# Banded attention moved between the query projections, with the bias, the sign and the maximum in one instruction

## The diff under test

The stage becomes a list of steps. The projections are cut into 48 chunks, the values are projected with the tokens on the partitions (so they need no transposes), and from chunk 17 on the scores, transposes and value products of one block each stand behind a chunk: `S` of a block, `T` two chunks later, `PV` at least three later. The last head pair's blocks stand between the tiles of the output projection. One VectorE instruction per head adds the bias, changes the sign and takes the minimum (the negated maximum) with the sink; the bias of a head pair is laid out ahead by GpSimd. The weights are transposed unscaled; the inverse sums are spread over 64 columns, turned by 4 transposes per head pair, and multiplied onto the output of the pair. The two halves of a pair alternate in the value product.

The diff, cut to its core (most removed lines stand in the kernel above):

```diff
@@ -366,14 +366,14 @@
             for k in range(whole):
                 if k % 2 == 0:
                     t.wait_ge(*c.at("wlo", self.unit(h, k)))
-                if h == 0:
-                    if between:
-                        between(t, k)
-                    t.wait_ge(*c.at(*ready(k)))
                 if not self.kind and (h, k) == (1, 12):
                     for i in range(4):
                         self.turn_t(t, i, 0)
                 for i in range(4):
+                    if h == 0 and between:
+                        between(t, k, i)
+                    if h == i == 0:
+                        t.wait_ge(*c.at(*ready(k)))
                     self.tile_t(t, h, k, i, xh, xl)
         for i in range(4):
             for k in range(K - 2 * LAST, K):
...
@@ -1116,176 +1119,308 @@
...
+    def bank(self, p):
+        return p if p < 4 else p % 2
+
+    def order(self):
+        place = {}
+
+        def put(chunk, turn, *steps):
+            place.setdefault(chunk, []).extend((turn, step) for step in steps)
+
+        for m in range(28):
+            s = m + (17 if m < 8 else 20)
+            put(s, 3, ("S", m))
+            put(s + 2, 2, ("T", m))
+            put(max(s + 3, 25 if m < 4 else 27), 1, ("PV", m))
+            if m % 4 == 3:
+                put(s + 1, 4, ("es", m // 4))
+                put(s + 2, 4, ("er", m // 4))
+                put(max(s + 3, 25), 4, ("rt", m // 4))
+                put(max(s + 3, 25), 5, ("o", m // 4))
+        put(self.chunks, 0, ("store", 0))
+        put(self.chunks, 6, ("S", 28), ("ahead", 14))
+        self.steps = []
+        for p, name in enumerate(self.slots):
+            n = 8 if name == "v" else 4
+            for q in range(n):
+                self.steps.append(("mm", p, q))
+                if q == n - 1:
+                    self.steps.append(("evac", p))
+                self.steps += [x for _, x in sorted(place.pop(self.first[p] + q, []), key=lambda x: x[0])]
+        for chunk in sorted(place):
+            self.steps += [x for _, x in sorted(place[chunk], key=lambda x: x[0])]
+        self.late = {(1, 0): [("store", 1), ("S", 29)], (1, 1): [("T", 28)], (1, 2): [("store", 2), ("ahead", 15)], (2, 0): [("S", 30)], (2, 1): [("T", 29)],
+                     (2, 2): [("store", 3)], (3, 0): [("S", 31)], (3, 1): [("T", 30)], (3, 2): [("store", 4), ("es", 7), ("ahead", 16)], (4, 1): [("T", 31)],
+                     (4, 2): [("er", 7)], (4, 3): [("store", 5)], (5, 0): [("PV", 28), ("PV", 29)], (5, 1): [("rt", 7), ("store", 6)],
+                     (5, 2): [("PV", 30), ("PV", 31)], (5, 3): [("o", 7), ("store", 7), ("ahead", 17)]}
+
...
+    def held(self, b):
+
+        return (2, 3) if b < 7 else (4, 5)
+
     def tensor(self, t):
+        for step in self.steps:
+            self.step_t(t, *step)
+
+    def between(self, t, k, i):
+
+        if (k, i) == (0, 2):
+            t.wait_ge(*self.c.at("wo", 6))
+        if (k, i) == (0, 3):
+            t.wait_ge(*self.c.at("wrr", 6))
+        for step in self.late.get((k, i), ()):
+            self.step_t(t, *step)
...
+            for i in range(4):
+                sl = slice(i * P, i * P + P)
+                o = c.bank(i // 2)[:, 2 * P * (i % 2):2 * P * (i % 2) + 2 * P]
+                t.matmul(o, c.xh[:, q, sl], wh, start=q == 0 and i % 2 == 0, stop=False)
+                t.matmul(o, c.xh[:, q, sl], wl, start=False, stop=False)
+                ins = t.matmul(o, c.xl[:, q, sl], wh, start=False, stop=q == KD - 1 and i % 2 == 1)
...
+        elif kind == "S":
+            m, = a
+            x, i = divmod(m, 4)
+            j0, j1 = self.near(i)
+            if m == 0:
+                for p in (0, 1):
+                    t.wait_ge(*at("wev", p))
+            if i == 0:
+                t.wait_ge(*at("wev", x + 2 if x < 2 else x + 3))
+            if m:
+                t.wait_ge(*at("wmax", m - 1, 1))
+            for g in range(2):
+                d = slice(64 * g, 64 * g + 64)
+                ins = t.matmul(c.bank(4 + g)[:, 0:(j1 - j0 + 1) * P], self.q[d, x, i * P:(i + 1) * P],
+                               self.k[d, x // 4, j0 * P:(j1 + 1) * P], start=True, stop=True)
+            ins.then_inc(*up("wqk", m))
+        elif kind == "T":
+            m, = a
+            j0, j1 = self.near(m % 4)
+            if m:
+                t.wait_ge(*at("wpt", m - 1))
+            for g in range(2):
+                t.wait_ge(*at("wexp", m, g))
+                for j in range(j1 - j0 + 1):
+                    ins = t.transpose(c.bank(6 + g)[:, j * P:(j + 1) * P], self.pp[m % 3][:, g, j * P:(j + 1) * P], c.ident)
+            ins.then_inc(*up("wturn", m))
+        elif kind == "PV":
+            m, = a
+            x, i = divmod(m, 4)
+            j0, j1 = self.near(i)
+            b = c.bank(self.held(x)[0])
+            t.wait_ge(*at("wpt", m))
+            if m == 0:
+                t.wait_ge(*at("wev", 4, 1))
+            if i == 0:
+                t.wait_ge(*(at("wo", x - 1) if 0 < x < 7 else at("wev", 2) if x == 0 else at("wmax", 31, 1)))
+            for j in range(j0, j1 + 1):
                 for g in range(2):
...
+                    v0 = (x // 4) * P + 64 * g
+                    ins = t.matmul(b[64 * g:64 * g + 64, i * P:(i + 1) * P], self.vt[:, j, v0:v0 + 64],
+                                   self.pt[m % 6][:, g, (j - j0) * P:(j - j0 + 1) * P], start=j == j0, stop=j == j1)
+            ins.then_inc(*up("wpv", m))
+        elif kind == "rt":
+            x, = a
+            b = c.bank(self.held(x)[1])
+            t.wait_ge(*at("wrs", x))
+            t.wait_ge(*(at("wrr", x - 1) if 0 < x < 7 else at("wev", 3) if x == 0 else at("wmax", 31, 1)))
+            for i in range(4):
+                ins = t.transpose(b[:, i * P:(i + 1) * P], self.rs[:, i * P:(i + 1) * P], c.ident)
+            ins.then_inc(*up("wrt", x))
...
+                    a.wait_ge(*at("wturn", m - 3))
                 for g in range(2):
-                    a.activation(p[:, g, 0:w], s[:, g, 0:w], EXP, bias=sm[:, g:g + 1], accum_out=sm[:, 2 + g:3 + g]).then_inc(*up("wexp", n, g))
-                a.wait_ge(*at("wmax", n, "es"))
-                a.activation(sm[:, 4:6], sm[:, 4:6], EXP).then_inc(*up("wexp", n))
-            if 0 <= m - 4:
-                n = m - 4
-                x, i = self.blocks[n]
-                if i == 3:
-                    a.wait_ge(*at("wpv", n))
...
+                a.wait_ge(*at("wturn", m))
+                if m >= 6:
+                    a.wait_ge(*at("wpv", m - 6))
+                a.activation(self.pt[m % 6][:, :, 0:w], c.ps[:, 6:8, 0:w], COPY).then_inc(*up("wpt", m))
...
+                if x >= 2:
+                    a.wait_ge(*at("wo", x - 2))
+                a.activation(c.tmp[x % 2], c.bank(self.held(x)[1]), COPY).then_inc(*up("wrr", x))
...
+            elif kind == "S":
+                m, = y
+                x, i = divmod(m, 4)
...
+                w, d0 = (j1 - j0 + 1) * P, (j0 - i + 1) * P
...
                 for g in range(2):
...
+                    if m >= 2:
+                        v.wait_ge(*at("wexp", m - 2, g))
+                    v.tensor_tensor_reduce(out=self.sx[m % 2][:, g, 0:w], in0=c.bank(4 + g)[:, 0:w], in1=self.bias[:, 2 * (x % 2) + g, d0:d0 + w], scale=-1.0,
+                                           scalar=self.nsink[:, 2 * x + g:2 * x + g + 1], op0=ADD, op1=MIN,
+                                           accum_out=self.top[:, x % 2, i, g:g + 1]).then_inc(*up("wmax", m, g))
+            elif kind == "es":
+                x, = y
+                v.wait_ge(*at("wmax", 4 * x + 3, 1))
+                if x >= 2:
+                    v.wait_ge(*at("winv", x - 2, "sum"))
+                v.tensor_tensor(self.es[:, x % 2, :, :], self.top[:, x % 2, :, :], over(c.col(V_SINK + 2 * x, 2), 4), ADD).then_inc(*up("wes", x))
+            elif kind == "er":
+                x, = y
+                r = self.sums[:, x % 2, :, :]
+                v.wait_ge(*at("wex", x))
+                v.wait_ge(*at("wexp", 4 * x + 3, 1))
+                v.tensor_tensor(r, r, self.es[:, x % 2, :, :], ADD).then_inc(*up("winv", x, "sum"))
+                v.wait_ge(*at("winv", x, "sum"))
+                v.reciprocal(r, r).then_inc(*up("winv", x))
+            elif kind == "o":
+                x, = y
+                v.wait_ge(*at("wpv", 4 * x + 3))
+                v.wait_ge(*at("wrr", x))
+                v.tensor_tensor(self.res[:, x, :], c.bank(self.held(x)[0]), c.tmp[x % 2], MULT).then_inc(*up("wo", x))
...
+        g.wait_ge(*at("wtb"))
+        for x in range(2):
+            self.slopes(g, x)
+        for kind, *y in self.all():
+            if kind == "er":
+                x, = y
+                g.wait_ge(*at("winv", x))
+                if x:
+                    g.wait_ge(*at("wrt", x - 1))
+                g.tensor_copy(blocks(self.rs[:, :], 64), along(self.sums[:, x % 2, :, :].rearrange("p i g -> p (i g)"), 64)).then_inc(*up("wrs", x))
+                if x < 6:
```

(198 more changed lines are left out.)

41 lines of the change are left out of this document (3 added, 38 removed).

## What the kernel has to compute

```python
q = p[..., :nq].reshape(B, nb, BLOCK, N_KV_HEADS, GROUP, HEAD_DIM)
...
s = jnp.einsum('bnqkgd,bnskd->bnkgqs', q, kw).astype(jnp.float32) * (HEAD_DIM ** -0.5)
...
s = s - slopes[:, :, None, None] * dist
s = jnp.where(valid[None, :, None, None], s, MASK_VALUE)
m = jnp.maximum(jnp.max(s, axis=-1, keepdims=True), sink_l)
pe = jnp.exp(s - m)
attn = pe / (jnp.sum(pe, axis=-1, keepdims=True) + jnp.exp(sink_l - m))
o = jnp.einsum('bnkgqs,bnskd->bnqkgd', attn, vw.astype(jnp.float32)).reshape(B, S, nq)
return o.astype(x.dtype) @ w_out
```

## The kernel as it stood

| | |
|---|---|
| time, median of 3 (lowest to highest) | 3451.5 us (3446.54 to 3451.91) |
| profiled execution: its own time, its span | 3450.28 us, 3448.5 us |
| TensorE matmul, VectorE, ScalarE, GpSimd busy, share of the span | 96%, 44%, 34%, 5% |
| granted TensorE clock, mean | 0.991 |
| granted clock, 1440 to 1445 and 1445 to 1450 us (the first blocks) | 0.80, 0.52 |
| granted clock, 1530 to 1535 and 1535 to 1540 us (the last blocks) | 0.50, 0.65 |
| a 128x512 projection matmul, start to start, back to back | 0.23 us |
| bias pass on VectorE (L1249), median of one (two per block) | 0.484 us |
| maximum on VectorE (L1255), median of one (one per block) | 0.821 us |

### One profiled run, no edit

One profiled execution on the slowest core, in us unless ns is written; L12 is line 12 of the kernel. 1 busy time (PEld: TensorE's weight loads), 2 busy tenths in 40 slices (PEclk: granted clock), 3 DMA queues, 4 the chain that ended last, 5 costly groups with the idle time before them and its releaser, 6 DMA issues. The chain is left out here.

```text
span 3448.5 us, 44862 instructions
## 1 busy us (share of the span) xinstructions
PE 3318.3 (96%) x18746; PEld 2745.5 (80%) x18746; DVE 1512.3 (44%) x2385; ACT 1160.5 (34%) x1971; POOL 157.5 (5%) x184
## 2 busy tenths in 40 slices
PE   8999999999999999989999898999999989999999
PEld 7888888888888888758888676778888766788887
DVE  3332544533253325465333575654332566553332
ACT  3221344222222222462222344443222344442221
POOL 0000111000000000020000100100000000000000
PEclk9999999999999999999999999999999999999999
DMA  4223222223323332202222221112333221123332
GB/s 166 95 96 116 90 80 80 86 98 98 110 86 98 97 99 101 80 13 80 98 98 99 90 97 53 38 68 86 98 98 110 90 71 56 38 83 101 98 102 70
DMA packets 88872, 302.50 MB, mean 88 GB/s; under 512 B 9504, under 2 KB 14880, under 8 KB 88672
## 3 DMA queue, kind: packets, MB, share of 16 engines
q1 hardware_dynamic: 88672, 299.64, 26.3%
HBM read 297.38 MB, written 2.23 MB: 87 GB/s over the span
## 5 line engine op out<-in xcount | busy, mean ns | idle before, releaser
L231 PE MATMUL ps<-xh,whi 128*128 128x512 f32 (+1 forms) x2680 | 1009.1, 377 | 27.9 <-DMA res<-in_tab 11.7
L232 PE MATMUL ps<-xl,whi 128*128 128x512 f32 (+1 forms) x2680 | 998.8, 373 | 0.0
L233 PE MATMUL ps<-xh,wlo 128*128 128x512 f32 (+1 forms) x2680 | 998.7, 373 | 0.0
L212 DVE TENSOR_TENSOR wlo<-raw,whi 128x1024 fp32r<-128x1024 f32 x535 | 648.8, 1236 | 667.3 <-ACT whi L204 666.9
L204 ACT ACTIVATE whi<-raw 128x1024 fp32r<-128x1024 f32 x535 | 547.8, 1050 | 518.0 <-PE ps L354 488.6
L231 PEld LDWEIGHTS ps<-xh,whi 128*128 128x128 f32 x2680 | 506.8, 189 | 129.1 <-issue 16.1
L233 PEld LDWEIGHTS ps<-xh,wlo 128*128 128x128 f32 x2680 | 507.2, 189 | 88.4
L232 PEld LDWEIGHTS ps<-xl,whi 128*128 128x128 f32 x2680 | 507.3, 189 | 85.7 <-issue 1.0
L698 DVE TENSOR_TENSOR tmp<-tmp,ps 128x512 f32<-128x512 f32 x132 | 90.8, 688 | 806.7 <-ACT tmp L683 741.6
L353 PE MATMUL ps<-wlo,hh 128*128 128x512 f32 x1056 | 415.6, 394 | 0.0
L352 PE MATMUL ps<-whi,hh 128*128 128x512 f32 x1056 | 415.3, 393 | 0.0
(11 more groups left out here) (306 smaller groups left out, 3326.1 us busy)
## 6 DMA issues: line engine op xcount, KB each, us to landing
raw<-in_w SPq DMA_DIRECT2D x535, 512.0 KB, 3.3
rows<-in_row SPq DMA_DIRECT2D x15, 512.0 KB, 4.5
xr<-in_xt SPq DMA_DIRECT2D x2, 1024.0 KB, 7.1
xr<-in_x SPq DMA_DIRECT2D x1, 2048.0 KB, 7.8
mn<-bounds SPq DMA_DIRECT2D x8, 256.0 KB, 4.8
out<-tmp SPq DMA_DIRECT2D x4, 256.0 KB, 3.0
out<-rows SPq DMA_DIRECT2D x4, 256.0 KB, 2.3
ntb<-in_tab SPq DMA_DIRECT2D x2, 320.0 KB, 3.5
```

Source lines behind the costliest of these rows:

```text
L212: v.tensor_tensor(self.wlo[u % NW][:, :], self.raw[u % NRAW][:, :], f32(self.whi[u % NW][:, :]), SUB).then_inc(*self.up("wlo", u))
L231: t.matmul(out, wh, xh, start=first, stop=False)
L232: t.matmul(out, wh, xl, start=False, stop=False)
L233: return t.matmul(out, wl, xh, start=False, stop=last)
```

## A guess before measuring

It took lone band attention, with TensorE waiting on the VectorE and ScalarE chain, as the bound. Its 102 us would become some 79 (67+4.5+4+4-1), with 3 kept back for stalls: 3431 us, 20 less, range 3424 to 3442.

## On the chip

Run time stayed within half a per cent, down by 0.22%.

The changed kernel takes 3441.7 us (median of 10, 3437.35 to 3444.41) against 3449.0 (median of 10 of the kernel before, 3443.93 to 3451.91). The ratio is 0.9978, 95% interval 0.9968 to 0.9988: faster by 7.3 us, 0.2%. In a second comparison it was 3440.7 against 3451.9, ratio 0.9960 (0.9945 to 0.9975).

A forecast was written before the change was run, and what follows sets the result against it.

The forecast's parts named there:

- the mechanism that was named: In the attention: seven of eight heads' pairs go between projection matmuls, so that the path there is TensorE's own work.
- the returns from the attention's narrow matmuls to the projections' wide ones: On TensorE, between attention blocks and projections: about 0.1 us added per return to wide matmuls, 4 us in all.
- The cost of the 32 blocks: Attention on TensorE: scores, transposes and values at a mean of 2.1 us per block, 67 us for 32.
- the new transposes of the inverse sums: Attention on TensorE: 32 added transposes, at the price of the transposes, 4.5 us.
- the transposes of the values that fell away: In the stage: 8 transposes of v are taken away, 1 us.
- The price taken from the other mixer for alternating halves: Value products of a three-tile block: 12 records take 0.88 us with the head halves alternating, instead of 1.15.
- a two-tile block: Attention on TensorE: 0.70 us of scores and two thirds of the rest, about 1.75 us per block.
- two fused instructions of 0.6 us: VectorE's part of a block: perhaps 0.6 us each, so it should not bound a slot of about 3.5 us.
- a chain laid bare where the output projection begins: At tile 6: an exposed chain of some 4 us, since banks 2 and 3 are wanted right after.
- blocks that are bunched up: In the attention: 3 us kept back for stalls where blocks stand close together.
- The way that was named for the time to end on the other side: On VectorE: fused bias, scale and minimum at 1.9 us each, making about 3465 us; slower was given 0.05.

## Afterwards

### Why the prediction was wrong

The forecast was 3431 us, 20 less than before, and the kernel took 3441.7, 7.3 less. (The kernel before, 3451.5 us when the forecast was made, came to 3449.0 in that comparison.) The direction held, and so did, in the main, the mechanism that was named, that TensorE's own work becomes the path there (78.8 of the 89.2 us that the attention adds to the stage, the returns included); the size was off by more than half. Two terms of the sum failed: the returns from the attention's narrow matmuls to the projections' wide ones were put at 4 us and cost 9.5, and the wait for the output bank at each change of head pair, 6.1 us, had no term of its own. The sum also left out that the time of the unchanged code moves from trace to trace.

The main cause of the gain is that the attention's blocks stand between projection matmuls. With the 28 blocks that do so put behind the projections instead, and all else of the change kept, the kernel took 3467.1 us against 3440.7 for the change in the same comparison: 26.4 us, and 15 more than the kernel before (3451.9). The shorter chain of a block is not a gain in itself here. What it adds between the projections is not shown, since the old blocks were not run there. The alternating halves are one part of the gain that stands by itself: 16 groups of twelve records at 0.81 us instead of 1.07 make an estimated 4.2 us, and with the blocks behind the projections they take 0.81 as well. Two things make the place matter: waits of TensorE between blocks have something to run in (10.4 us of waits in the stage against 25.4 with the blocks alone), and TensorE's clock stays up (by 5 us windows 3.4 us were lost to it in the stage against 17.1 with the blocks alone, where behind a wait of 2.8 us it was 0.50 and six transposes took 1.54 us instead of 0.87).

Step by step, for "the stage", from the attention's first projection to the next layer's first matmul, which went from 221.6 to 208.3 us in the profiled executions, where about 202 was forecast:

- The cost of the 32 blocks and of the new transposes of the inverse sums on TensorE was put at 67 and 4.5 us. Right, and a little high: they took 65.8 and 3.5. Of the 1 us for the transposes of the values that fell away nothing is seen: what surrounds the attention in the stage took 119 us in both. The price taken from the other mixer for alternating halves, 0.88 us for 12 records instead of 1.15, is what the changed kernel shows too. In the three-tile blocks the order of the two 64-column halves changed and the group of twelve records went from 1.07 to 0.81 us from start to start; the eight records of a two-tile block take 0.59 us in either order. Why the order matters to the one group and not to the other no run shows. By the forecast's own terms a two-tile block comes to 1.68 us and not 1.75; the trace has 1.80.
- VectorE was said to bound nothing with two fused instructions of 0.6 us. Right: 0.63 us each with the read-out, and it is 38% busy where it was 85%.
- The returns from narrow to wide matmuls were put at 0.1 us each, 4 us in all. This term was mis-sized. It is near what the first wide matmul alone shows: 0.31 us from start to start against 0.23, where a row begins behind transposes in the kernel before (1404.79 to 1405.10). But six wide matmuls with a return take 1.59 us against 1.36 in a row, 0.23 each in the query projections, and the 41 returns of the stage cost 9.5 us, about 1.2 of which is the low clock at the first tile of the output projection (0.50 from 1520 to 1522 us; that tile lies 1.4 above an unbroken row). With two blocks behind every twelve wide matmuls a return cost 0.23 us as well, so the price goes with the number of returns.
- Waits were put at 4 us for a chain laid bare where the output projection begins, and 3 were kept back for blocks that are bunched up. They came to 10.4. The exposed chain was 3.4 of it, near its 4; the step that failed is that no other recurring wait was seen. There is a single output bank, so at each change of head pair the next value product waits until the pair before is multiplied by its turned inverse sums. Four such waits of 1.5 us, 6.1 in all. From the transposes of the sums to the end of that multiplication it is 3.4 us, and six wide matmuls cover 1.6 of it; with the blocks behind the projections nothing does, and the wait is 2.8. With the transposes of the inverse sums, and with them ScalarE's copy of these, moved ahead of the next block's scores and exponentials, the four waits shrank to 1.5 us in all, the stage to 202.7, twice, and the kernel to 3432.4 us (against 3440.7 there). That one line brings the size that was forecast, but by another sum: the returns still cost more than twice their term.
- The sum took the times of the unchanged code as fixed. They are not: in the profiled executions the code ahead of the stage took 4.5 us longer and the code behind it 1.4 us longer. The low clock at three places ahead (around 380, 415 and 635 us) accounts for the 4.5: 6.8 us lost to it against 1.7. This loss differs between executions of one kernel: the one with the transposes moved lost 5.1 us in one trace and 6.9 in another, and the kernel before ran its last lone blocks at a clock of 0.50 and 0.65 in one trace and 1.00 in the other, its stages 3.7 us apart. What sets it no run shows: before lost 1.7 ahead of the stage in both of its traces and every other kernel 5.1 or more, and whether a kernel's layout has a part in that is open. The stage won 13.2 us against the first trace of before and 9.6 against the second; the medians differ by 7.3 us in one comparison and 11.3 in another. How much of the 4.5 and 1.4 us enters the medians no run shows.

The way that was named for the time to end on the other side, a fused instruction of 1.9 us, did not come: it takes 0.55 us and its read-out 0.08. The time lies inside the range of 3424 to 3442, at its upper end, but by the width of the range and not by its terms. Of the attention's terms, the returns were 5.5 us too low and the waits 3.4, the value transposes' 1 us did not show, and the blocks and the new transposes were 2.2 too high: 7.7 us in all. The unchanged code brought another 5.9 in the profiled executions. With the sum's rounding (102 for 102.3, 20 for 20.5) that is, to 0.2 us, the 12.7 us by which the gain fell short.

### What to carry to other kernels

Work that is interleaved to fill an engine's waits still has its own rings: count for each buffer how many steps lie between its last use and its next, the output bank as well as the score bank, and put the step that frees it as early as its inputs allow, on every engine that has a part in it. Moving one such step took 5.6 us off the stage, twice, and 8.3 off the time in one comparison, where the whole change had brought 7.3 to 11.3. Price each alternation between narrow and wide matmuls from a place where the same alternation stands in the trace, for all groups and not for the first matmul alone; and compare a stage between two fixed events of the trace, and in two traces, before believing a difference of totals of 0.2%: one stage of an unaltered kernel moved by 3.7 us with the clock.

### What the runs showed that was not expected

- Blocks with a shorter chain ran slower alone than the old ones: 3467.1 us against 3451.9, because the wait at each head pair grew to 2.8 us and the granted clock fell behind it, in the stage 17.1 us summed by windows against 3.4 in the changed kernel.
- The changed kernel showed nearly the same instants of low clock in two executions (stage start at 1371.20 and 1371.22 us), and the kernel before, with the same instructions up to there, 1366.68 and 1367.03.
- The same last lone blocks of the kernel before cost 3.7 us more or less by the clock alone, with the same waits of 0.7 to 1.0 us between them (0.97, 0.90, 0.90, 0.69) at a clock of 1.00 as at 0.50.
